# A two-layer hybrid diffusion step: modulation vectors made from raw fp32 weights with two columns moving, in six places of the schedule

## Chip, cores, metric

One core of one Trainium2 chip. The metric is the device time of one launch in microseconds; the time of before is the median of 3 runs.

## What is computed

Two groups of tokens (512 latent, 128 context; width 1024) go through two layers. What matters here is the modulation: six vectors a layer for each of two conditions, by which every normalised token and every residual is scaled and shifted.

```
mod_ctx = (silu(c_ctx) @ w_mod[l] + b_mod[l])[None, None, :]
mod_lat = (silu(c) @ w_mod[l] + b_mod[l])[:, None, :]
shift1, scale1, gate1, shift2, scale2, gate2 = jnp.split(mod, 6, axis=-1)
h = rms_norm(x, lp["g_norm1"]) * (1 + scale1) + shift1
mixed, ctx_t = token_mixing(h, lp, lam_init, ctx)
x = x + gate1 * mixed
h = rms_norm(x, lp["g_norm2"]) * (1 + scale2) + shift2
x = x + gate2 * expert_choice_ffn(h, lp["w_router"], lp["w_e_gate"], lp["w_e_up"], lp["w_e_down"])
```

w_mod is 2 x 1024 x 6144 fp32, 50.3 MB: 96 blocks of 128 x 1024 (512 KB), eight for each of the 12 vectors. token_mixing is one input projection, four attention branches with gates, and an output projection; the ffn gives each of 16 experts the 64 + 16 tokens that score highest in its column.

## The kernel before, in words

All of it is one program with an instruction list for each engine, ordered by hand; semaphores hold them together. Large matmuls are exact to fp32 by splitting: ScalarE writes the high half of a weight block (split_high, line 1023), VectorE the low half (split_low, line 1312), and TensorE makes three fp32r products of them (three, lines 465 to 467). Weights come through a ring of 8 slots, 16 in the experts (SyncE's fill, line 515; the experts' matrix, line 589). The small products of attention (scores, line 809; values, line 837) take their operands raw in fp32. Transposes are TensorE products with the identity (lines 620, 936, 939, 949, 981).

**Modulation** comes first, for both layers. For each of 12 vectors (q = 6 l + s) eight blocks are loaded (line 522), split, and used as the moving operand against the two conditions, split in four columns (mod_rows, lines 639 to 642): 512 columns a matmul. ScalarE copies the rows out (line 1041), a product with pair_sum adds the halves and the bias (line 652), VectorE copies that, for a scale vector as (1 + s) times the norm's gain (lines 1358, 1360), and GpSimd stores it in DRAM (mod_store, line 1771). Every norm and residual later loads what it needs broadcast to 128 partitions (mod_in, line 1780; gate1_b and gate2_b). TensorE waits for the last sum before layer 0.

**A layer** then runs: norm 1, tile by tile (rms line 1064, stats lines 1378 to 1394, norm_turn line 620), each tile followed by W_in's part D for it; parts Aq and Akv; 80 attention units with the other projections spread between them; the output projection with the residual and norm 2; the router's logits; then a gap in which VectorE makes the softmax and the top-k (lines 1634 to 1655) while TensorE only turns the affinities (line 936) and the results (line 939) and waits; the gather of the first expert's rows (line 1914), their turn (rows_turn, line 949), and 16 experts, 14 of them in a loop. GpSimd scatters each expert's rows into x in DRAM (line 1923). At the turn of the layers the last scatter, the load of x and norm 1's first statistics lie in a row, and TensorE waits.

What sets the order around the change: SyncE's one list of fills; TensorE's list; ScalarE's and VectorE's lists of splits; GpSimd's list of stores, loads and gathers.

Of the kernel before, what the change touches and what calls it, by code (L numbers as in the profile page):

```python
# [38 lines left out]
N_MOD = 6 * D // NW  # L39
CH_MOD = NQ * N_MOD * L  # L40
# [6 lines left out]
N_CHUNKS = CH_MOD + L * CH_LAYER  # L47
# [165 lines left out]
def chunk_no(l, c):  # L213

    return CH_MOD + l * CH_LAYER + c


def width_of(g):

    c = (g - CH_MOD) % CH_LAYER  # L220
    if CH_MOD <= g < N_CHUNKS:
        for pc in STREAM:
            if pc[0] == "W" and CHUNK0[pc] <= c < CHUNK0[pc] + NQ:
                return W_IN[pc[1]][1]
    return NW


def plan_ring():
# [4 lines left out]
    for g in range(N_CHUNKS):  # L233
        e = (g - CH_MOD) % CH_LAYER - CH_DENSE if g >= CH_MOD else -1
# [13 lines left out]

def hybrid_step(nc, x_prompt, x_sample, cache_diff_k, cache_diff_v, cache_na_k, cache_na_v, cache_swa_k,
# [7 lines left out]
    with ctx:  # L259
# [103 lines left out]
        csT = sb("csT", [P, KD, 4], F32R)  # L363
        modrow = U[0:5, 2048:4096].rearrange("p (b n) -> p b n", b=2)
        modsum = U[0:2, 4096:6144].rearrange("p (b n) -> p b n", b=2)
        g_row = U[0:2, 6144:7168]
        pair_sum = sb("pair_sum", [5, 2])
# [25 lines left out]
        bm_full = [sem(f"bm_full{i}") for i in range(2)]  # L393
        cs_ready, pair_ready = sem("cs_ready"), sem("pair_ready")
        mod_row, mod_sum = sem("mod_row"), sem("mod_sum")
        mod_out = [sem(f"mod_out{i}") for i in range(2)]
        g_row_in = sem("g_row_in")
        eps_set, sq_done = sem("eps_set"), sem("sq_done")
        gain_in = [sem(f"gain_in{i}") for i in range(2)]
        sum_ready = sem("sum_ready")  # L400
# [41 lines left out]
        N_CONST = 6  # L442
# [59 lines left out]
        def _(sp):  # L502
            sp.dma_start(ident[:, :], k_ident).then_inc(const_in, 16)
            with nc.allow_non_contiguous_dma("columns of small vectors"):
                sp.dma_start(cT[:, 0, :], c_ctx.rearrange("(k p) -> p k", p=P)).then_inc(const_in, 16)
                sp.dma_start(cT[:, 1, :], c[0].rearrange("(k p) -> p k", p=P)).then_inc(const_in, 16)
# [9 lines left out]

            for g in range(CH_MOD):
                q, k = divmod(g, KD)
                l, s = divmod(q, 6)
                if g >= RING:  # L520
                    sp.wait_ge(ring_used, g - RING + 1)
                sp.dma_start(ring[:, g % RING, :, :].rearrange("p h n -> p (h n)"),
                             w_mod[l, k * P:(k + 1) * P, s * D:(s + 1) * D]).then_inc(ring_full[g % RING], 16)
            for l in range(L):
                if l:


                    sp.wait_ge(lg_full, l)
                    sp.wait_ge(on_ready, T * l)
                row = lambda a: a.rearrange("(a n) -> a n", a=1)  # L530
# [10 lines left out]
                for dst, src in small:  # L541
                    sp.dma_start(dst, src).then_inc(small_in, 16)
                for dst, src in [
# [9 lines left out]
                ]:  # L553
                    sp.dma_start(dst, src).then_inc(small_in, 16)
# [9 lines left out]
                for kind, i in STREAM:  # L564
                    if kind == "W":
                        dense(w_in[l], *W_IN[i])
                    elif kind == "G":
# [7 lines left out]
                def matrix(w, n, g, i=None):  # L575

                    for k in range(KD):
# [7 lines left out]
                        if i is None and SLOT[g + k] == 13:  # L585
                            sp.wait_ge(norm_tr, 2 * T * (2 * l + 2))
# [23 lines left out]
        def _(pe):  # L610
# [13 lines left out]

            pe.wait_ge(const_in, 16 * N_CONST)
            pe.wait_ge(cs_ready, 4)
            pe.wait_ge(pair_ready, 2)

            def mod_rows(q):

                for k in range(KD):
                    g = KD * q + k
                    pe.wait_ge(low_dve, g + 1)
                    if k == 0 and q >= 2:
                        pe.wait_ge(mod_row, q - 1)
                    for h in range(2):
                        b = 2 * (q % 2) + h
                        if k:
                            mm(bank(b)[0:2, :], csT[:, k, 0:2], low[:, g % RING, h, :], start=False, stop=False, skip_group_check=True)
                        ins = mm(bank(b)[0:4, :], csT[:, k, :], high[:, g % HIGH, h, :], start=(k == 0), stop=(k == KD - 1))  # L640
                        if k == 0:
                            ins = mm(bank(b)[0:2, :], csT[:, k, 0:2], low[:, g % RING, h, :], start=False, stop=False, skip_group_check=True)
                    ins.then_inc(ring_used, 1)

            def mod_tail(q):

                pe.wait_ge(mod_row, q + 1)
                pe.wait_ge(bm_full[q % 2], 16 * (q // 2 + 1))
                if q >= 2:
                    pe.wait_ge(sum_ready, q - 1)  # L650
                for h in range(2):
                    ins = mm(bank(4 + 2 * (q % 2) + h)[0:2, :], pair_sum[:, :], modrow[:, q % 2, h * NW:(h + 1) * NW], start=True, stop=True)
                ins.then_inc(mod_sum, 1)

            for q in range(L * 6):
                mod_rows(q)
# [1344 lines left out]
```

## Time and profile before

| | us |
|---|---|
| median of 3 runs | 2970.03 (2969.05 to 2973.06) |
| profiled execution, whole | 2971.26 |
| profiled execution, span of its instructions | 2969.3 |
| TensorE busy | 2683.4 (90%) |
| VectorE busy | 1972.7 (66%) |
| ScalarE busy | 1587.9 (53%) |
| GpSimd busy | 465.1 (16%) |
| chain of waits: share of TensorE | 77% |
| mean granted TensorE clock | 0.963 of 2.4 GHz |

The span is one execution from its first to its last instruction; 1.96 us of its time lie around it. Matmuls are pipelined and their ends are modelled, so where they follow each other the distance of their starts tells more than the duration of one. PE is TensorE, PEld its weight loads, DVE VectorE, ACT ScalarE, POOL GpSimd, SP SyncE. PEclk is the granted share of 2.4 GHz: 1.00, or 0.50 for 1.2 GHz.

### The profile page before, as it was taken

How to read it: one execution, taken by the hardware profiler on the slowest of the kernel's cores; microseconds unless marked ns; L12 is line 12 of the kernel's file. 1: busy time of each engine (PE TensorE's matmuls, PEld its weight loads, DVE VectorE, ACT ScalarE, POOL GpSimd, SP SyncE). 2: the span in 40 equal slices, each digit the busy share in tenths (PEclk: the TensorE clock that was granted, in tenths of full speed). 3: DMA queues.
4: the chain of work that ended last, by engine and by line, in shares of the span. 5: the costliest groups of instructions: out<-in, count | busy, mean ns of one | idle time of the engine just before them, and what ended most of it. 6: DMA issues, size and time to landing. Idle time of an engine off the chain costs nothing.

```text
span 2969.3 us, 40730 instructions
## 1 busy us (share of the span) xinstructions
PE 2683.4 (90%) x13616; PEld 1914.1 (64%) x13616; DVE 1972.7 (66%) x3045; ACT 1587.9 (53%) x2302; POOL 465.1 (16%) x363
## 2 busy tenths in 40 slices
PE   6889999999995899999979989998999499999994
PEld 1267777777774566666648777777777366666662
DVE  7863366444437799999966346643435699999994
ACT  6743444333323677777753444433422387777773
POOL 1003000221210121111111100031122112212101
PEclk9889999999997899999989999999999699999997
DMA  9931111121333899999972211121124399999994
GB/s 363 363 130 56 38 45 43 43 71 36 121 133 121 293 383 375 378 385 381 381 256 79 74 33 37 36 79 36 57 100 168 116 367 384 379 378 381 374 386 139
DMA packets 191305, 593.75 MB, mean 200 GB/s; under 512 B 23753, under 2 KB 33799, under 8 KB 191175
## 3 DMA queue, kind: packets, MB, share of 16 engines
q1 hardware_dynamic: 171638, 527.66, 48.0%
q0 software_dynamic: 19536, 64.38, 7.4%
q8 instruction: 79, 1.29, 0.2%
q14 instruction: 52, 0.42, 0.0%
HBM read 566.73 MB, written 25.23 MB: 199 GB/s over the span
## 4 chain that ended last, share of the span: by engine, by line
PE 77%; DVE 8%; issue 5%; ACT 5%; DMA 3%; POOL 0%; SPq 0%; ACTq 0%; DVEq 0%; POOLq 0%
PE bank L465 21%; PE bank L467 20%; PE bank L466 20%; PE bank L837 4%; PE bank L809 4%; PE bank L827 2%; DVE low L1312 2%; ACT high L1023 2%; DMA ring<-in_w_mod 2%; DVE st L1557 1%; PE bank L981 1%; PE bank L949 1%; PE bank L640 1%; DVE sigr L1487 1%; DVE att L1392 1%
## 5 line engine op out<-in xcount | busy, mean ns | idle before, releaser
L1023 ACT ACTIVATE high<-ring 128x1024 fp32r<-128x1024 f32 (+1 forms) x1008 | 1056.2, 1052 | 422.4 <-PE bank L467 372.8
L1710 DVE TENSOR_TENSOR low<-ring,high 128x1024 fp32r<-128x1024 f32 x736 | 880.3, 1220 | 72.6 <-ACT high L1023 70.9
L465 PE MATMUL bank<-high,hT_high 128*128 128x512 f32 (+2 forms) x1280 | 519.5, 406 | 25.6 <-ACT sigr L1092 13.6
L466 PE MATMUL bank<-low,hT_high 128*128 128x512 f32 (+2 forms) x1280 | 484.2, 378 | 0.0
L467 PE MATMUL bank<-high,hT_low 128*128 128x512 f32 (+2 forms) x1280 | 482.9, 377 | 0.0
L1312 DVE TENSOR_TENSOR low<-ring,high 128x1024 fp32r<-128x1024 f32 (+2 forms) x272 | 323.2, 1209 | 139.1 <-ACT high L1023 137.9
L465 PE MATMUL bank<-high,xeT_high 128*80 128x512 f32 x1024 | 407.3, 398 | 2.1 <-DVE xeT_low L1317 2.1
L467 PE MATMUL bank<-high,xeT_low 128*80 128x512 f32 x1024 | 404.9, 395 | 0.0
L466 PE MATMUL bank<-low,xeT_high 128*80 128x512 f32 x1024 | 404.6, 395 | 0.0
L1193 ACT ACTIVATE att<-bank,st 128x640 f32<-128x640 f32 (+3 forms) x200 | 136.5, 683 | 351.1 <-DVE st L1562 256.3
L465 PEld LDWEIGHTS bank<-high,hT_high 128*128 128x128 f32 x1280 | 242.9, 190 | 79.0 <-ACT sigr L1092 18.2
L467 PEld LDWEIGHTS bank<-high,hT_low 128*128 128x128 f32 x1280 | 241.7, 189 | 47.6
L466 PEld LDWEIGHTS bank<-low,hT_high 128*128 128x128 f32 x1280 | 243.2, 190 | 32.0
L1557 DVE TENSOR_REDUCE st<-bank 128x1 f32<-128x640 f32 (+3 forms) x200 | 136.6, 683 | 116.9 <-PE bank L809 114.5
L465 PE MATMUL bank<-high,hidT_high 128*80 128x512 f32 x512 | 204.6, 400 | 10.6 <-DVE hidT_low L1317 8.9
L467 PEld LDWEIGHTS bank<-high,xeT_low 128*80 128x80 f32 x1024 | 152.2, 149 | 85.2 <-issue 1.8
L465 PEld LDWEIGHTS bank<-high,xeT_high 128*80 128x80 f32 x1024 | 152.3, 149 | 83.7 <-DVE xeT_low L1317 2.6
L466 PEld LDWEIGHTS bank<-low,xeT_high 128*80 128x80 f32 x1024 | 152.7, 149 | 80.8 <-issue 1.4
L466 PE MATMUL bank<-low,hidT_high 128*80 128x512 f32 x512 | 203.5, 397 | 0.0
L467 PE MATMUL bank<-high,hidT_low 128*80 128x512 f32 x512 | 202.9, 396 | 0.0
L1923 POOL DMA_INDIRECT x_resid<-oTr,idx_s x32 | 90.6, 2831 | 701.0 <-DVE oTr L1673 631.9
L1582 DVE TENSOR_SCALAR U<-bank,st 128x64 f32<-128x64 f32 x120 | 34.1, 284 | 212.6 <-PE bank L837 211.5
(240 smaller groups left out, 3386.8 us busy)
## 6 DMA issues: line engine op xcount, KB each, us to landing
ring<-in_w_e_gate SPq DMA_DIRECT2D x256, 512.0 KB, 6.0
ring<-in_w_e_up SPq DMA_DIRECT2D x256, 512.0 KB, 6.7
ring<-in_w_e_down SPq DMA_DIRECT2D x256, 512.0 KB, 6.5
ring<-in_w_mod SPq DMA_DIRECT2D x96, 512.0 KB, 6.5
ring<-in_w_gate SPq DMA_DIRECT2D x64, 512.0 KB, 4.8
ring<-in_w_in SPq DMA_DIRECT2D x24, 512.0 KB, 3.8
ring<-in_w_branch SPq DMA_DIRECT2D x16, 512.0 KB, 5.9
ring<-in_w_out SPq DMA_DIRECT2D x16, 512.0 KB, 4.5
```

The costliest lines, as they stand in the source:

```text
L465: nc.tensor.matmul(out, lhs[0], rhs_high, start=start, stop=False)
L466: nc.tensor.matmul(out, lhs[0], rhs_low, start=False, stop=False)
L467: return nc.tensor.matmul(out, lhs[1], rhs_high, start=False, stop=stop)
L809: ins = mm(ps[p % 2][:, col:col + w], qT[r0:r0 + rn, b, un["m"] * P:(un["m"] + 1) * P], kT[r0:r0 + rn, b, a:a + w], start=True, stop=True)
L827: ins = tr(dst, prob[:, un["passes"][0] % 4, i * P:(i + 1) * P], ident[:, :])
L837: ins = mm(bank(6, P, P + HD), probT[:, ui % 2, i * P:(i + 1) * P], v_src(un, kb), start=(i == 0), stop=(i == len(un["kb"]) - 1))
L1023: A(high[:, HSLOT[g], :, 0:w], ring[:, SLOT[g], :, 0:w], ACT.Copy).then_inc(high_done, 1)
L1193: A(prob[:, p % 4, 0:w], ps[p % 2][:, 0:w], ACT.Exp, bias=negm[:, p % 8:p % 8 + 1], scale=SCALE[un["br"]], accum_out=sm[:, p % 8:p % 8 + 1 ...
L1312: V.tensor_tensor(low[:, SLOT[g], :, 0:w], ring[:, SLOT[g], :, 0:w], high[:, HSLOT[g], :, 0:w].bitcast(F32), ALU.subtract).then_inc(low_dv ...
L1557: then(V.tensor_reduce(mx[:, c8:c8 + 1], S[:, 0:w], AX.X, ALU.max))
L1710: V.tensor_tensor(low[:, SLOT[ahead], :, :], ring[:, SLOT[ahead], :, :], high[:, HSLOT[ahead], :, :].bitcast(F32), ALU.subtract).then_inc( ...
L1923: pool.indirect_dma_start(out=x_dram, out_offset=bass.IndirectOffsetOnAxis(ap=idx_s[:, e, 0:1], axis=0), in_=ybuf[0:CAP, e, :], in_offset= ...
```

## The change

The modulation no longer goes through the ring. A block of w_mod is loaded raw into one of 12 places of 128 x 1024 (seven in U, one in sigr, four in M) and is the **stationary** operand, in eight pieces of 128 x 128, plain fp32; what moves is the condition's two columns csf[:, k, :]. The result is a vector in columns, [128, 2 x 8] in PSUM, to which one product adds the bias. ScalarE copies it to mcol; for a scale vector GpSimd makes (1 + s) times the gain on it; TensorE turns it into rows, ScalarE copies those, and GpSimd stores them in two DMAs. The 96 splits on ScalarE and VectorE, the split conditions, pair_sum and its products are gone.

The twelve vectors are made in places: three before norm 1 of layer 0; two between its tiles, four blocks a tile; four in layer 0's router gap (three before the top-k's results are turned, one before the first expert's rows); at the turn of the layers one before norm 1 and one between its tiles, two blocks a tile; one in layer 1's router gap. The first six blocks of a gap stand before the turn of the affinities. gate2_b is loaded behind the first gathers, and VectorE waits for it before the expert loop.

```diff
+VECTORS = [(0, 1), (0, 0), (0, 2), (0, 4), (0, 3),
+           (1, 1), (1, 0), (0, 5), (1, 2),
+           (1, 4), (1, 3), (1, 5)]
+MOD_BANK = [4, 6, 4, 6, 4, 0, 5, 0, 5, 6, 4, 5]
+GAINS = [n for n, (_, s) in enumerate(VECTORS) if s in (1, 4)]
+MOD_PLACE = {"front": range(0, 5), ("gap", 0): range(5, 9), "turn": range(9, 11), ("gap", 1): range(11, 12)}
...
+            sp.dma_start(b_rows[:, :], b_mod.rearrange("l (r p) -> (l r) p", p=P)).then_inc(first_in, 16)
+            for w, g_norm in enumerate((g_norm1, g_norm2)):
+                sp.dma_start(g_rows[w * L * KD:(w + 1) * L * KD, :], g_norm.rearrange("l (r p) -> (l r) p", p=P)).then_inc(first_in, 16)
...
+            def mod_fill(c):
+                n, k = divmod(c, KD)
+                l, s = VECTORS[n]
+                if MOD_FREE[c] is not None:
+                    sp.wait_ge(mod_used, MOD_FREE[c])
+                sp.dma_start(mod_slot[MOD_SLOT[c]], w_mod[l, k * P:(k + 1) * P, s * D:(s + 1) * D]).then_inc(mod_full[MOD_SLOT[c]], 16)
...
+                        if l and i == "D":
+                            sp.wait_ge(ring_used, chunk_no(l, 0))
+                            for k in range(3, 2 * KD):
+                                mod_fill(MOD_NO[1, 4] * KD + k)
...
                         if i is None and SLOT[g + k] == 13:
+                            sp.wait_ge(x_new, T * (l + 1))
+                            for j in range(2):
+                                mod_fill(MOD_PLACE["gap", l][0] * KD + j)
+                            sp.wait_ge(xn_ready, T * (2 * l + 2))
+                            for j in range(2, 6):
+                                mod_fill(MOD_PLACE["gap", l][0] * KD + j)
                             sp.wait_ge(norm_tr, 2 * T * (2 * l + 2))
...
                 matrix(w_e_up, 0, g0 + CH_GATE0)
+                for j in range(6, KD * len(MOD_PLACE["gap", l])):
+                    mod_fill(MOD_PLACE["gap", l][0] * KD + j)
...
+            def mod_chunk(c):
+                n, k = divmod(c, KD)
+                l, s = VECTORS[n]
+                cols = bank(MOD_BANK[n], 0, 2 * KD).rearrange("p (g b) -> p g b", g=2)
+                if k == 0:
+                    if n >= 2:
+                        pe.wait_ge(mod_rows, n - 1)
+                    r0 = (6 * l + s) * KD
+                    own = ident[0:L * 6 * KD, r0:r0 + KD].rearrange("p (g b) -> p g b", g=1).broadcast_to([L * 6 * KD, 2, KD])
+                    mm(cols, b_rows[:, :], own, start=True, stop=False, skip_group_check=True)
+                pe.wait_ge(mod_full[MOD_SLOT[c]], 16 * MOD_FILLS[c])
+                for b in range(KD):
+                    ins = mm(cols[:, :, b], mod_slot[MOD_SLOT[c]][:, b * P:(b + 1) * P], csf[:, k, :],
+                             start=False, stop=(k == KD - 1), skip_group_check=True)
+                ins.then_inc(mod_used, 1)
...
+            def mod_turn(n):
+                pe.wait_ge(mod_cols, n + 1)
+                tr(bank(MOD_BANK[n], P, 2 * P)[0:2 * KD, :], mcol[:, :], ident[:, :]).then_inc(mod_turned, 1)
+            for n in range(3):
+                mod_chunks(n, 0, KD)
+                mod_turn(n)
...
                     if m < T - 1:
                         norm_turn(q1, m + 1, 0)
+                        share = 2 * len(woven)
+                        for i in range(m * share, (m + 1) * share):
+                            mod_chunk(woven[i // KD] * KD + i % KD)
                     pe.wait_ge(norm_low, 2 * (T * q1 + m + 1))
                     dense_tile(("W", "D"), m)
...
+                n0 = MOD_PLACE["gap", l][0]
+                mod_chunks(n0, 0, 6)
                 pe.wait_ge(aff_ready, l + 1)
...
                 ins.then_inc(affT_tr, 1)
+                mod_chunks(n0, 6, KD)
+                mod_turn(n0)
+                for n in MOD_PLACE["gap", l][1:3]:
+                    mod_chunks(n, 0, KD)
+                    mod_turn(n)
                 pe.wait_ge(top_ready, l + 1)
...
+                for n in MOD_PLACE["gap", l][3:]:
+                    mod_chunks(n, 0, KD)
+                    mod_turn(n)
                 pe.wait_ge(topT_ready, l + 1)
                 rows_turn(0, 16 * (NE // 2 * l + 1))
...
+            def mod_gain_cols(n):
+                pool.wait_ge(mod_gain, GAINS.index(n) + 1)
+                l, s = VECTORS[n]
+                r0 = (L * (s // 3) + l) * KD
+                then(G.tensor_scalar(mcol[:, :], mcol[:, :], 1.0, None, ALU.add))
+                cols = mcol[:, :].rearrange("p (g b) -> p g b", g=2)
+                own = gcol[:, r0:r0 + KD].rearrange("p (g b) -> p g b", g=1).broadcast_to([P, 2, KD])
+                G.tensor_tensor(cols, cols, own, ALU.mult).then_inc(mod_cols, 1)
...
+                early = MOD_PLACE["gap", 0][0:2] if l == 0 else []
+                for n in early:
+                    if n in GAINS:
+                        mod_gain_cols(n)
+                    mod_store(n)
                 gather(0, NE * l + 1)
                 gather(1, NE * l + 2)
+                mod_store(MOD_NO[l, 5])
+                pool.wait_ge(mod_out, 32 * (MOD_NO[l, 5] + 1))
+                pool.dma_start(gate2_b[0:CAP_S, :], mod_dram[l, 1:2, 5 * D:6 * D].broadcast_to([CAP_S, D])).then_inc(gate2_in, 16)
+                pool.dma_start(gate2_b[CAP_S:CAP, :], mod_dram[l, 0:1, 5 * D:6 * D].broadcast_to([CAP_P, D])).then_inc(gate2_in, 16)
```

## Rows read from the trace of the kernel before

**Rows 1.** Busy time by stretch: modulation, experts of layer 0 (columns in the first line)

```profile
core 0: us, PE busy (x) PEld busy (x) DVE busy (x) ACT busy (x) POOL busy (x), PEclk, DMA share, GB/s
0.00:160.00 160.00, 127.47 (x425) 32.28 (x426) 125.51 (x121) 111.03 (x122) 18.17 (x39) 0.91 0.96 360
...
974.00:1542.00 568.00, 558.58 (x2553) 359.50 (x2552) 515.65 (x552) 436.67 (x477) 98.41 (x29) 0.99 0.99 365
```

**Rows 2.** Groups (count | busy us, mean ns | idle before), 0 to 170 us: low halves

```profile
L1312 DVE TENSOR_TENSOR low<-ring,high 128x1024 fp32r<-128x1024 f32 x96 | 113.6, 1216 | 25.0 <-ACT high L1023 24.4
```

**Rows 3.** Timeline (start us, length us, what, [idle before]): first split, norm 1, part Aq

```profile
9.39 1.06 ACT L1023 ACTIVATE high<-ring 128x1024 fp32r<-128x1024 f32 x1 [0.71 <-DMA ring<-in_w_mod]
...
185.43 1.03 PE L620 MATMUL bank<-ident,att 128*128 128x128 f32 x8
...
190.84 1.04 PE L620 MATMUL bank<-ident,att 128*128 128x128 f32 x8
...
206.19 0.28 PE L465 MATMUL bank<-high,hT_high 128*128 128x256 f32 x1
```

**Rows 4.** Timeline, TensorE: one unit of probabilities times values, and what follows

```profile
301.03 1.22 PE L837 MATMUL bank<-M,att 128*128 128x64 f32 x10
302.09 0.27 PE L785 MATMUL bank<-ident,sigr 128*96 128x128 f32 x1
```

**Rows 5.** Timeline, weight loads: 378 us (clock 1.2 GHz), 1658 us (clock 2.4 GHz)

```profile
378.36 0.34 PEld L465 LDWEIGHTS bank<-high,hT_high 128*128 128x128 f32 x1
378.58 0.33 PEld L466 LDWEIGHTS bank<-low,hT_high 128*128 128x128 f32 x1
...
1658.37 0.19 PEld L465 LDWEIGHTS bank<-high,hT_high 128*128 128x128 f32 x1
1658.49 0.19 PEld L466 LDWEIGHTS bank<-low,hT_high 128*128 128x128 f32 x1
```

**Rows 6.** Busy time by stretch, columns as rows 1: where the clock falls and rises

```profile
370.00:376.60 6.60, 4.79 (x36) 3.55 (x37) 5.84 (x16) 4.87 (x11) 0.77 (x2) 1.00 0.54 158
376.60:380.00 3.40, 3.40 (x16) 2.60 (x13) 2.85 (x6) 1.53 (x4) 0.35 (x1) 0.51 0.22 83
929.50:936.00 6.50, 4.51 (x63) 3.92 (x61) 1.09 (x1) 2.87 (x6) 0.00 (x0) 0.99 0.57 230
936.00:980.00 44.00, 7.72 (x27) 4.74 (x28) 31.09 (x70) 8.98 (x11) 5.32 (x2) 0.50 0.07 19
1534.00:1547.00 13.00, 8.37 (x37) 5.06 (x35) 4.48 (x5) 2.70 (x3) 1.39 (x1) 1.00 0.39 96
1547.00:1568.00 21.00, 4.84 (x20) 4.43 (x21) 7.92 (x10) 7.89 (x14) 4.86 (x9) 0.51 0.68 238
```

**Rows 7.** Timeline, TensorE, and line L939: the two router gaps

```profile
933.98 0.23 PE L918 MATMUL bank<-ident,sigr 16*128 16x16 f32 x1 [0.20 <-ACT sigr L1227]
...
972.76 1.30 PE L949 MATMUL bank<-ident,U 80*128 80x80 f32 x8 [9.40 <-DMA U<-x_normed,idx_g]
...
2323.54 0.23 PE L918 MATMUL bank<-ident,sigr 16*128 16x16 f32 x1 [0.20 <-ACT sigr L1227]
2330.65 1.24 PE L936 MATMUL bank<-ident,lg 128*16 128x128 f32 x5 [6.88 <-DVE lg L1642]
...
L939 PE MATMUL bank<-ident,sigr x2: 242/242/242, 963.1 to 2352.6; 16*80 16x16 f32 x2
```

**Rows 8.** Timeline, TensorE: turn of the layers, first matmul of part Aq

```profile
1562.23 1.94 PE L620 MATMUL bank<-ident,att 128*128 128x128 f32 x8 [19.87 <-DVE att L1394]
...
1592.63 0.28 PE L465 MATMUL bank<-high,hT_high 128*128 128x256 f32 x1
```

**Rows 9.** Lines L1771 and L1780: a vector's store, and its broadcast back

```profile
DMA to landing us min/median/max: 1.7/5.3/6.1
...
DMA to landing us min/median/max: 5.1/7.9/14.1
```

**Rows 10.** Timeline: transposes of expert rows; group: small POOL operations

```profile
991.65 0.72 PE L949 MATMUL bank<-ident,U 80*128 80x80 f32 x8
...
L1748 POOL TENSOR_TENSOR oTr<-U,rope 128x128 f32<-128x128 f32 x32 | 14.6, 455 | 26.8 <-ACT U L1084 24.9
```

More of the change, by code:

```diff
@@ L247, with plan_mods @@
 LOOP_FILLS = 2 * CH_EXP // RING_E
+VECTORS = [(0, 1), (0, 0), (0, 2), (0, 4), (0, 3),
+           (1, 1), (1, 0), (0, 5), (1, 2),
+           (1, 4), (1, 3), (1, 5)]
+MOD_NO = {v: n for n, v in enumerate(VECTORS)}
+MOD_BANK = [4, 6, 4, 6, 4, 0, 5, 0, 5, 6, 4, 5]
+GAINS = [n for n, (_, s) in enumerate(VECTORS) if s in (1, 4)]
+MOD_PLACE = {"front": range(0, 5), ("gap", 0): range(5, 9), "turn": range(9, 11), ("gap", 1): range(11, 12)}
+MOD_SLOTS = ["U0", "U1", "U2", "U3", "U4", "U5", "U6", "S0", "M0", "M1", "M2", "M3"]
+def plan_mods():
+    slot, fills, free = [], [], []
+    count, last = {}, {}
+    order = {"front": ["U0", "U1", "U2", "U3", "U4", "U5", "U6"], "turn": ["U0", "U1", "U2", "U3", "U4", "U5", "U6"]}
+    for place, vectors in MOD_PLACE.items():
+        last = {}
+        names = order.get(place, ["U5", "U6", "M0", "M1", "M2", "M3"])
+        for i in range(KD * len(vectors)):
+            if place == "turn":
+                name = "S0" if i == 2 else names[(i - (i > 2)) % len(names)]
+            else:
+                name = names[i % len(names)]
+            count[name] = count.get(name, 0) + 1
+            slot.append(name)
+            fills.append(count[name])
+            free.append(None if name not in last else last[name] + 1)
+            last[name] = len(slot) - 1
+    return slot, fills, free
+MOD_SLOT, MOD_FILLS, MOD_FREE = plan_mods()
 def hybrid_step(nc, x_prompt, x_sample, cache_diff_k, cache_diff_v, cache_na_k, cache_na_v, cache_swa_k,
@@ L529, in _ @@
                     sp.wait_ge(on_ready, T * l)
+                    sp.wait_ge(xe_tr, 2 * NE * l)
+                    sp.wait_ge(top_ready, l)
+                    for k in range(3):
+                        mod_fill(MOD_NO[1, 4] * KD + k)
                 row = lambda a: a.rearrange("(a n) -> a n", a=1)
@@ L621, in turn4 @@
                 ins.then_inc(done, 1)
[L625 to L656, printed above, removed]
-                if q:
-                    mod_tail(q - 1)
@@ L662, in _, with mod_chunks @@
+            def mod_chunks(n, a, b):
+                for k in range(a, b):
+                    mod_chunk(n * KD + k)
+            def mod_turn(n):
[4 more added lines that the diff above has]
+                mod_turn(n)
             for l in range(L):
@@ L739, in qm @@
                     ins.then_inc(qm_full, 1)
+                after_woven = woven[-1] + 1
                 norm_turn(q1, 0, 0)
@@ L1115, in ct_out @@
                     ins.then_inc(ct_ev, 1)
+                woven = [MOD_NO[0, 4], MOD_NO[0, 3]] if l == 0 else [MOD_NO[1, 3]]
                 rms(q1, 0)
+                mod_evac(woven[0] - 1)
                 for m in range(T):
@@ L1280, in _ @@
                     split_high(g0 + j)
+                for n in MOD_PLACE["gap", l]:
+                    mod_evac(n)
                 rows_high(0, 2 * NE * l)
```

225 lines of the change are left out of this document (113 added, 112 removed).

## Prediction

> **What bounds the kernel now.** I read the stretches by stage first [rows 1]. In the first 160 us the 96 blocks of w_mod come in at 360 GB/s with the DMA engines 0.96 busy, VectorE is busy 125.5 us and TensorE 127.5: the modulation is bound by its transfers, with VectorE close behind, and it is wholly serial with the rest. VectorE's share is mostly the low half of each block (113.6 us for 96, [rows 2]). Norm 1 follows, woven with part D of W_in, and part Aq starts at 206.19 [rows 3]. The experts (974 to 1542) are bound by TensorE and DMA together (0.98 and 0.99) and give nothing back. Between them TensorE waits in three places: from 934 and from 2323.8 for the router's top-k [rows 7], and 19.87 us at the turn of the layers [rows 8]. These are the cover that the change wants to use. The clock is at 1.2 GHz in all three [rows 6].
>
> **The price of the new operation.** A block of 128 x 1024 is now eight stationary operands of 128 x 128, raw fp32, with two columns moving. The nearest row is attention's P times V, raw fp32, 128 x 128 stationary, 64 columns moving: ten records in 1.22 us for the five products of one unit, two records each, and the next operation starts 1.06 after the first [rows 4], so they follow each other every 0.106 us. Two columns can't shorten that if the weight load sets it, and it does: the loads follow each other every 0.11 to 0.12 us at 2.4 GHz, and at 1.2 GHz the second comes 0.22 after the first [rows 5]. So between the two rows (0.112) a block costs 16 x 0.112 = 1.79 us at 2.4 GHz and 16 x 0.217 = 3.47 us at 1.2. Bounds: below, transposes of 80 rows load 128 columns every 0.069 us (eight in 0.72, [rows 10]), 1.1 us a block, so that the transfer, 0.524 MB at 360 GB/s or 1.46 us, would bound; above, loads that don't overlap at all, 16 x 0.33 = 5.3 us. I take the cadence of raw fp32, which is the same form.
>
> The Trainium skill (TensorE: Matmul & The Clock Gate, section LDWEIGHTS) gives a load of 128 columns as 107 ns and names no dependence on the clock. The trace agrees at 2.4 GHz and not at 1.2, where it shows 0.217; by the page's figure a block would be 1.7 us everywhere, and the kernel would come out as in the second rival.
>
> **Which clock.** The decision of this case. In 370 to 376.6 TensorE was busy 4.79 us of 6.6 and its weight loads 3.55, more than half of the time, and the clock still fell to 1.2 GHz for the next 3.4 us; in 929.5 to 936 (narrow router matmuls, 4.51 busy of 6.5) it fell too [rows 6]. The loads didn't hold it. With two columns the array streams far less than in either. So I take 1.2 GHz in every stretch made of such products, with the rest of the transition as the rows show it: after dense work ends at 1542.3 the clock is high until 1547, some 4 to 5 us, and after dense work starts at 974 it is low until about 980, 5 to 7 us [rows 6].
>
> **Part by part**, against the profiled execution (span 2969.3, time 2971.3; the median of the runs, 2970.0, is 1.2 lower).
>
> Front, three vectors. The first block is there at 9.39 [rows 3]; the six first loads, two of them new, are no more than before. 24 x 3.47 = 83.3; three bias products and the turn of the gains, some 1.0; behind each vector TensorE waits for the columns' copy, and for the gain vector also for two POOL operations (0.46 each for 128 x 128, [rows 10]): estimates of 3.0 + 0.8 + 0.8. First turn of norm 1 at 98.3. Its gains are stored after vector 2 at 69, land 5.3 later and come back 8 to 14 later [rows 9], 83 to 89, then 3 us of statistics: ready, but only by 6 us. The transfers (24 blocks at 1.46) are twice as fast as TensorE and hidden. The splits of 96 blocks are gone and save nothing by themselves.
>
> Between norm 1's tiles, 16 blocks. Without them a tile takes 5.41 us (185.43 to 190.84, [rows 3]), 0.87 of it the turn, 4.53 the matmuls. With four blocks between: about 4 us at 2.4 GHz do 2.3 blocks, the other 1.7 take 5.9; then the matmuls run low for about 5 us and need 7.0; with the turn 17.9. The first tile is all low: two turns 3.5, 13.9, 7.0 = 24.4; then 3 x 17.9 and the last 4.5: 82.6. Aq starts at 180.9 instead of 206.2: **-25**.
>
> Router gap 0, 32 blocks. TensorE is free from 934.2 and turned the first expert's rows at 972.76 [rows 7]. Now six blocks stand before the turn of the affinities, 18 more before the turn of the top-k, eight more before the rows. 32 x 3.47 = 111, less 1 for the first 2 us at full clock; four bias products 1.6; four waits 3.0 + 3 x 0.8; the turns 1.5. The rows start at 1052.7: **+80**. VectorE's top-k (22 us) lies under it, and so does the gather, behind the last eight blocks. The queues: SP issues the last 26 blocks behind the expert's fills and is never late at one block per 3.5 us; POOL has two stores before the gather, done by 1022.
>
> Turn of the layers, eight blocks before the norm and eight woven. TensorE is free at 1542.4. 2.8 blocks at full clock, then 5.2 x 3.47 = 18; bias and gain wait 3.4: first turn at 1569 instead of 1562.2. The transfers of five blocks wait for the last expert, then share the queues with the scatter and x; that is about 7 us of transfer under 26 us of TensorE. Woven, two blocks a tile: first tile 3.5 + 6.9 + 7.0 = 17.4, three at 0.9 + 4.5 + 5.5 = 10.9, the last 4.5: 54.6, against 30.4 (1562.23 to 1592.63, [rows 8]). Together **+31**.
>
> Router gap 1, eight blocks. Six stand before the turn of the affinities: 2323.8 + 20.8 + 0.4 - 1 = 2344, against 2330.65: **+13**. The other two lie under the top-k. VectorE now waits for gate 2's broadcast before its expert loop; store, 5 us, and load, 8, end some 3 us after the gather, while the first matrix (10 us) is split ahead: nothing. If that cover were gone, 3 us a layer.
>
> Sum: -25 + 80 + 31 + 13 = +99, 2971.3 + 99 = 3070, of which a few us lie in my waits; I say **3068**.
>
> **Rivals.** *1. The clock keeps what it has.* In front nothing raises it (3.47), but after dense work it holds at 2.4. Front and tiles: 98.3 + 24.4 + 3 x 12.6 + 4.5 = 165, -41; gap 0: 57.3 + 8.5 after 934.2, +27; turn +14; gap 1 +4. Sum +4: 2975. Against it stands the fall at 376.6, for it that branch A's loads there have 32 rows of the 128.
>
> *2. Faster: every block costs 1.79 us.* The mechanism is a clock that weight loads alone raise and hold, or loads that don't follow the clock. Front: 9.4 + 43 + 5.6 = 58; tiles 1.7 + 22.7 + 2.6 + 28.6 = 55.6, Aq at 113.6, -92.6; gap 0 +27; turn 0 + 14; gap 1 +4. Sum -47: 2924. The time moves by 86 us per us of block between this and the forecast, so it decides from 2.33 us a block, 0.146 a record: below, the kernel is faster. With transfers as the bound (1.46) it is -75, 2896. For it stands that a busy TensorE was at 2.4 GHz in most of the trace [rows 1]; against it rows 5 and 6. The Trainium skill (same page, Part 1) says that activity releases the throttle, and in Part 4 that transposes don't count as busy in the same way; whether loads count it doesn't say. If they did, this rival would hold, and no stretch of this trace has loads alone.
>
> *3. The change isn't what it says.* If the compiler makes one record of a product with two columns, a block is 1.74 us even at 1.2 GHz, and the time is that of rival 2. The rows of the same form show two.
>
> **How the numbers follow.** Forecast 0.70, rival 1 0.10, rival 2 with its floor and rival 3 0.18, something else that is slower 0.02. The forecast's own range is 3010 (the clock stays up through most woven blocks and half of a gap) to 3120 (a record every 0.25, waits of 2 us a vector more). The range for 8 in 10 reaches from the forecast down over rival 1: 2950 to 3120; rival 2 is left out. 0.2% is 6 us, about what a measurement of this kernel can tell from none. Rival 1 lies near that edge: its 0.10 goes 0.02 to faster, 0.04 to same, 0.04 to slower. Faster 0.20, same 0.04, slower 0.76.
>
> **What would show it.** In the profile after: the granted clock of the first 90 us near 0.5 and the new matmuls' records 0.21 to 0.22 apart; Aq's first matmul near 181; the router gap of layer 0 about 118 us long, TensorE busy in it with the new line; the first turn of layer 1 some 26 us after the last expert; the second gap 13 longer. A clock of 1.0 in front, or records 0.11 apart in the gaps, makes the prediction wrong, and with both it is faster.

## The result: 3.1% slower, and the profile after

The changed kernel takes 3063.20 us (median of 4 runs, 3062.31 to 3065.36) against 2969.54 us for the kernel before in the same comparison (4 runs). The ratio is 1.0314, 95% interval 1.0298 to 1.0329. The prediction was 3068, slower. The profiled execution took 3062.31 us, with a span of 3060.4.

The page's busy part, its chain of waits (one line cut out of it) and the group of the new products in the kernel after:

```profile
PE 2871.5 (94%) x14757; PEld 2202.0 (72%) x14757; DVE 1844.0 (60%) x2922; ACT 1481.9 (48%) x2206; POOL 462.2 (15%) x367
...
PE bank L501 21%; PE bank L503 20%; PE bank L502 20%; PE bank L715 10%; PE bank L919 4%; PE bank L891 4%; PE bank L909 2%; ACT high L1116 1%; DVE low L1419 1%; PE bank L693 1%; PE bank L1038 1%; PE bank L1073 1%; DVE st L1637 1%; DVE sigr L1567 1%; DVE att L1472 1%
...
L715 PE MATMUL bank<-csf,U 128*128 128x2 f32 x1136 | 217.4, 328 | 0.6 <-DMA U<-in_w_mod 0.6
```

Line 715 is the product with two moving columns. It holds 10% of the chain that ended last and waits for data 0.6 us in all: where it stands it is the bound, and its weights are there before it needs them.

The timeline of TensorE in front (start us, length us, what, [idle before]) answers to [rows 3]:

```profile
8.46 27.47 PE L715 MATMUL bank<-csf,U 128*128 128x2 f32 x128 [0.60 <-DMA U<-in_w_mod]
36.96 0.38 PE L726 MATMUL bank<-ident,mcol 128*16 128x128 f32 x1 [1.03 <-POOL mcol L1844]
...
65.60 27.45 PE L715 MATMUL bank<-csf,U 128*128 128x2 f32 x128
93.32 0.38 PE L726 MATMUL bank<-ident,mcol 128*16 128x128 f32 x1 [0.28 <-ACT mcol L1133]
93.49 1.91 PE L693 MATMUL bank<-ident,att 128*128 128x128 f32 x8
98.27 1.97 PE L693 MATMUL bank<-ident,att 128*128 128x128 f32 x8 [2.86 <-DVE att L1474]
```

One vector of eight blocks is 128 records in 27.45 us, so 3.43 us a block and 0.214 a record, the cadence of weight loads at 1.2 GHz [rows 5]. The first turn of norm 1 comes at 93.49; part Aq starts at 179.53 where it was 206.19 [rows 3]. Busy time by stretch (us, then busy us of PE, PEld, DVE, ACT and POOL, PEclk, DMA share, GB/s) answers to [rows 1, 6]:

```profile
93.00:181.00 88.00, 84.86 (x437) 83.13 (x437) 18.96 (x26) 16.55 (x37) 3.58 (x8) 0.81 0.27 84
181.00:911.00 730.00, 684.79 (x3875) 551.62 (x3874) 350.98 (x808) 271.65 (x562) 110.22 (x117) 0.99 0.24 78
911.00:1027.00 116.00, 113.09 (x527) 110.82 (x527) 29.77 (x68) 9.28 (x19) 11.28 (x14) 0.50 0.43 133
1027.00:1597.00 570.00, 561.54 (x2605) 364.52 (x2604) 515.96 (x552) 436.20 (x475) 100.52 (x30) 0.99 1.00 368
1597.00:1670.00 73.00, 67.90 (x353) 66.27 (x354) 19.84 (x26) 16.53 (x35) 8.81 (x15) 0.67 0.41 148
2399.00:2460.00 61.00, 36.69 (x211) 33.40 (x210) 31.90 (x70) 12.30 (x18) 7.58 (x6) 0.56 0.25 83
```

In the first router gap (911 to 1027) the loads are busy 110.8 of 116 us and the granted clock is 0.50, the 1.2 GHz level. The DMA engines are at 0.43. This row is the core of the result: TensorE is full, at half its clock, with nothing else near a limit.

| step | before | after | difference | predicted |
|---|---|---|---|---|
| start of part Aq, layer 0 | 206.2 | 179.5 | -26.7 | -25 |
| Aq to the router's last logits turn | 728 | 729 | +1 | 0 |
| router gap 0, to the turn of the rows | 38.8 | 113.2 | +74.4 | +80 |
| experts of layer 0 | 569.6 | 567.3 | -2.3 | 0 |
| turn of the layers, to part Aq | 50.3 | 83.1 | +32.8 | +31 |
| router gap 1 | 38.5 | 50.1 | +11.6 | +13 |

A gap is counted from the start of the logits' last turn to the start of the turn of the first expert's rows. The rows sum to +91; the spans differ by 91.1 (3060.4 and 2969.3), and the stretches that the table leaves out (layer 1 from Aq to its logits, its experts) are the same within 0.2.

### The profile page after: what moved, and what is told of

It reads as the page before. It is cut to its first block, busy times and chain, and to the rows that moved or that the text cites. A ratio compares the mean times of both kernels' runs of the same rounds, so it can differ in the third digit from the quotient of the medians.

```text
span 3060.4 us, 42686 instructions
## 1 busy us (share of the span) xinstructions
PE 2871.5 (94%) x14757; PEld 2202.0 (72%) x14757; DVE 1844.0 (60%) x2922; ACT 1481.9 (48%) x2206; POOL 462.2 (15%) x367
## 4 chain that ended last, share of the span: by engine, by line
PE 84%; DVE 6%; issue 5%; ACT 4%; DMA 1%; POOL 0%; SPq 0%; ACTq 0%; DVEq 0%; POOLq 0%
PE bank L501 21%; PE bank L503 20%; PE bank L502 20%; PE bank L715 10%; PE bank L919 4%; PE bank L891 4%; PE bank L909 2%; ACT high L1116 1%; DVE low L1419 1%; PE bank L693 1%; PE bank L1038 1%; PE bank L1073 1%; DVE st L1637 1%; DVE sigr L1567 1%; DVE att L1472 1%
## 5 line engine op out<-in xcount | busy, mean ns | idle before, releaser
L1116 ACT ACTIVATE high<-ring 128x1024 fp32r<-128x1024 f32 (+2 forms) x912 | 956.5, 1052 | 375.6 <-PE bank L503 372.1
L501 PE MATMUL bank<-high,hT_high 128*128 128x512 f32 (+2 forms) x1280 | 527.1, 412 | 25.2 <-ACT sigr L1192 13.6
L502 PE MATMUL bank<-low,hT_high 128*128 128x512 f32 (+2 forms) x1280 | 491.5, 384 | 0.0
L503 PE MATMUL bank<-high,hT_low 128*128 128x512 f32 (+2 forms) x1280 | 489.4, 382 | 0.0
L1419 DVE TENSOR_TENSOR low<-ring,high 128x1024 fp32r<-128x1024 f32 (+2 forms) x176 | 208.7, 1202 | 191.6 <-ACT high L1116 191.1
L715 PE MATMUL bank<-csf,U 128*128 128x2 f32 x1136 | 217.4, 328 | 0.6 <-DMA U<-in_w_mod 0.6
L715 PEld LDWEIGHTS bank<-csf,U 128*128 128x128 f32 x1136 | 217.3, 300 | 0.9 <-DMA U<-in_w_mod 0.7
```

The costliest lines, as they stand in the source:

```text
L501: nc.tensor.matmul(out, lhs[0], rhs_high, start=start, stop=False)
L502: nc.tensor.matmul(out, lhs[0], rhs_low, start=False, stop=False)
L503: return nc.tensor.matmul(out, lhs[1], rhs_high, start=False, stop=stop)
L715: ins = mm(cols[:, :, b], mod_slot[MOD_SLOT[c]][:, b * P:(b + 1) * P], csf[:, k, :], start=False, stop=(k == KD - 1), skip_group_check=True)
L1116: A(high[:, HSLOT[g], :, 0:w], ring[:, SLOT[g], :, 0:w], ACT.Copy).then_inc(high_done, 1)
L1419: V.tensor_tensor(low[:, SLOT[g], :, 0:w], ring[:, SLOT[g], :, 0:w], high[:, HSLOT[g], :, 0:w].bitcast(F32), ALU.subtract).then_inc(low_dv ...
```

## The experiments

Two questions: is the price of a block set by the clock, and is the loss TensorE's own work rather than transfers or places.

### Wider moving operands: 128, 64 and 32 columns

```diff
-        csf = sb("csf", [P, KD, 2])
+        csf = sb("csf", [P, KD, 3 * KD - 1])
...
-                    ins = mm(cols[:, :, b], mod_slot[MOD_SLOT[c]][:, b * P:(b + 1) * P], csf[:, k, :],
+                    moving = csf[:, k, KD - 1 - b:3 * KD - 1 - b].rearrange("p (r n) -> p r n", r=1).broadcast_to([P, reps, 2 * KD])
+                    ins = mm(outs, mod_slot[MOD_SLOT[c]][:, b * P:(b + 1) * P], moving,
```

The window of 16 columns puts the two results where block b wants them and adds zero elsewhere; it is moved 8, 4 or 2 times over, so what is computed beyond the two results is zeros and copies. The tile `csf` is zero but for the two columns. Loads, places and waits are the same, but for one wait at the start until `csf` is zeroed.

> Every product of the modulation moves 128 columns in place of two: the sixteen-column zero-padded window of the vectors eight times over, into 128 output columns of which the first sixteen are the result. Weight loads, transfers, places and waits are those of the changed kernel. Theory (a block costs 3.43 us because two moving columns leave the clock at 1.2 GHz): the array now streams, the granted clock is 1.0 in most of the front and of the gaps, a block falls to about 1.8 us (16 records of 0.112), the first turn of norm 1 comes near 58, gap 0 near 66 us instead of 113, and the time is near 2924 us, faster than the kernel before (2970). Rival A (a load-bound record follows the other at 0.214 us whatever moves, or the clock is low for another reason): front and gaps as in the changed kernel, time 3063. Rival B (a product of 128 raw fp32 columns costs more than its load, say 0.2 us a record even at 2.4 GHz): clock 1.0, but the time stays near 3050.

> As the run with 128 columns, but the window four times, 64 columns moving. Theory: half the streaming of 128 columns; the weight load still sets the cadence, so what comes out is the clock alone. If 64 columns hold the clock: as with 128, near 2924. If they leave it low in the front and hold it only for a while behind dense work: between 2940 and 3063. A rival (the record's cost is the load at a clock that doesn't matter): 3063 as with two columns.

> As before with 32 columns moving. Theory: too little streams; a record stays at 0.214 us and the time is within 10 us of 3063. If the number of moving columns doesn't matter and only that they are more than two does, it comes out with the run of 128 columns.

Measured: 128 columns 2938.21 us (2937.14 to 2939.18; ratio to the kernel before 0.9893, 0.9877 to 0.9910), 64 columns 3007.54 (four runs, 2980.30 to 3038.54; the ratio, 1.0104, 1.0021 to 1.0188, is of the three shorter ones), 32 columns 3057.90 (two runs; 1.0295, 1.0274 to 1.0316). One edit that only adds columns nobody needs turns 3.1% slower into 1.1% faster. TensorE's timeline with 128 columns, in front and in router gap 0:

```profile
25.44 14.47 PE L720 MATMUL bank<-csf,U 128*128 128x128 f32 x128
40.19 0.28 PE L731 MATMUL bank<-ident,mcol 128*16 128x128 f32 x1 [0.27 <-ACT mcol L1139]
40.30 0.39 PE L716 MATMUL bank<-ident,b_rows 96*128 96x128 f32 x2
44.51 16.20 PE L720 MATMUL bank<-csf,U 128*128 128x128 f32 x128 [3.82 <-DMA U<-in_w_mod]
60.98 0.28 PE L731 MATMUL bank<-ident,mcol 128*16 128x128 f32 x1 [0.27 <-ACT mcol L1139]
61.10 1.04 PE L695 MATMUL bank<-ident,att 128*128 128x128 f32 x8
...
868.52 7.32 PE L720 MATMUL bank<-csf,M 128*128 128x128 f32 x64
```

A vector is 14.47 us, a block 1.81, a record 0.113. The first vector, from 7.86 on, takes 16.21 us with no dense work ahead of it, so it begins slower and these products raise the clock by themselves. Beside them stand the stretches of the same kernel, gap 0 and the turn of the layers:

```profile
846.00:916.00 70.00, 66.78 (x611) 65.08 (x610) 31.71 (x70) 12.48 (x23) 11.28 (x14) 0.99 0.80 266
1486.00:1552.00 66.00, 52.32 (x361) 51.03 (x360) 19.36 (x25) 16.97 (x35) 7.21 (x15) 0.87 0.47 174
```

The granted clock in gap 0 is 0.99 where it was 0.50, and the same weight loads take half the time. Part Aq starts at 123.1 (-83.1 against before), gap 0 is 62.3 us (+23.5), the turn of the layers to part Aq 74.0 (+23.8), gap 1 42.3 (+3.8): -32.0, with the experts of layer 0 at -3 and the rest at +1; the spans differ by 34.0. Both rivals of that run fall. The time is 14 us over the 2924 that was expected: Aq is 10 us late, with waits of 3.82 for vector 2's blocks and 3.83 for the second tile, and the turn 10, where TensorE has 27.4 us without dense work before the norm and not 20.

With 64 columns the profiled execution (2992.82 us) shows the two levels side by side: a vector in front, half a vector in gap 0, and half a vector in gap 1.

```profile
65.79 27.52 PE L720 MATMUL bank<-csf,U 128*128 128x64 f32 x128
...
913.49 7.31 PE L720 MATMUL bank<-csf,M 128*128 128x64 f32 x64
...
2338.31 13.86 PE L720 MATMUL bank<-csf,M 128*128 128x64 f32 x64
```

A vector in front, where no dense work had run, takes 27.52 us. Half a one behind dense work takes 7.31 in gap 0, where the granted clock is 1.00 throughout (897 to 959), and 13.86 in gap 1, where it falls to the low level within 3 us of the first block:

```profile
2336.00:2352.00 16.00, 16.00 (x79) 16.00 (x78) 3.92 (x8) 6.37 (x8) 0.00 (x0) 0.51 0.29 96
```

So in gap 0 the clock stayed at the level it had, which is the mechanism of the prediction's rival 1, and in gap 1 of the same execution it did not; what decides between the two at 64 columns stays open. The four runs of this kernel lie 58 us apart, and their mean granted clock falls as their time grows (0.978 at 2980 us, 0.972, 0.963, 0.957 at 3038). Both gaps at the low clock are 59 us longer than both at the high one (113.2 and 62.3, 50.1 and 42.3). Only one run has a trace, so that the gaps are the cause is likely and not shown. With 32 columns a vector in front is 27.49 us (at 65.05), and gap 0, by stretch, is that of the kernel after, at 0.50:

```profile
911.00:1027.00 116.00, 113.09 (x526) 110.59 (x527) 29.43 (x68) 9.07 (x18) 11.28 (x14) 0.50 0.43 132
```

### One product of eight in the gaps and at the turn

```diff
-                for b in range(KD):
+                for b in range(1 if n in (5, 6, 7, 8, 9, 11) else KD):
```

> Leaves out seven of eight products of each weight block of the vectors made in the two router gaps and at the layer turn (their values are then wrong); the loads, the slots, the bias products, the turns and every wait stay. Theory (the gaps are longer by TensorE's own products): gap 0 (last turn of the logits to the first dense work of the experts) falls from 113 us to 39 to 45, gap 1 from 49.9 to 39 to 41, the turn of the layers loses some 9 + 9 us (idle part 25.7 to about 20, stage 57.4 to about 48, of which nothing for layer 0's own woven vectors), and the time is 3063 - 72 - 10 - 40 = about 2945 us. Rival (the gap is as long as the block transfers and the round of slots, that share the queues with the experts' first matrices): gap 0 stays over 80 us, 32 blocks x 1.46 us and waits, and the time stays over 3010.

Measured: 2979.36 us in one run, 34 above the expectation. Gap 1 is 38.7 us, as expected. Gap 0 is 40.9 us from the last logits turn to the turn of the rows (910.11 to 950.98, after 113.2), within 2.1 us of the kernel before [rows 7], with all 32 blocks still loaded. TensorE in the gap:

```profile
934.49 0.58 PE L715 MATMUL bank<-csf,U 128*128 128x2 f32 x2 [0.66 <-DMA U<-in_w_mod]
935.98 0.58 PE L715 MATMUL bank<-csf,M 128*128 128x2 f32 x2 [0.91 <-DMA M<-in_w_mod]
936.99 0.58 PE L715 MATMUL bank<-csf,M 128*128 128x2 f32 x2 [0.42 <-DMA M<-in_w_mod]
938.26 0.59 PE L715 MATMUL bank<-csf,M 128*128 128x2 f32 x2 [0.69 <-DMA M<-in_w_mod]
...
950.98 1.27 PE L1038 MATMUL bank<-ident,U 80*128 80x80 f32 x8
```

Now each block waits for its transfer, one every 1.2 us or so: that is the floor which transfers set, a third of the 3.43 us that TensorE takes. So 72 of the 74 us by which gap 0 had grown were the products alone.

The miss is at the turn of the layers. From the last expert product (1519.71) to the first turn of the norm (1546.36) it is 26.6 us; the kernel after has 25.7. The stage behind it, to part Aq, is 55.9 (57.4 in the kernel after). Under one us came of what was expected at the turn: seven of eight products of the vector ahead of the norm are out, and nothing is won. The expectation's sum took 40 us there, though its own terms were some 6 for the idle part and 9 for the stage; by those the time would have been about 2966 us and the miss 13, not 34.

### What else fills the turn: the transfers

The DMA issues of the turn's stretch (the last figure is the median us from issue to landing), first in the kernel before (1542 to 1563), then in the kernel after (1589 to 1615):

```profile
att<-x_resid POOLq DMA_DIRECT2D x5, 512.0 KB, 11.1
M<-mod_rows POOLq DMA_DIRECT2D x2, 512.0 KB, 7.1
oTr<-mod_rows POOLq DMA_DIRECT2D x2, 512.0 KB, 9.0
x_resid<-oTr,idx_s POOLq DMA_INDIRECT x1, 5.1
```

```profile
U<-in_w_mod SPq DMA_DIRECT2D x12, 512.0 KB, 7.3
att<-x_resid POOLq DMA_DIRECT2D x5, 512.0 KB, 14.9
M<-mod_rows POOLq DMA_DIRECT2D x2, 512.0 KB, 9.9
oTr<-mod_rows POOLq DMA_DIRECT2D x2, 512.0 KB, 11.5
x_resid<-oTr,idx_s POOLq DMA_INDIRECT x1, 9.6
```

Twelve blocks are issued in that window, not only the five of the vector ahead of the norm: seven of the woven vector's follow (its eighth comes after it). The scatter takes 9.6 us instead of 5.1 and the gain rows 9.9 and 11.5 instead of 7.1 and 9.0. Two runs cut those transfers to 128 of the 1024 columns, on top of the products left out:

```diff
-                sp.dma_start(mod_slot[MOD_SLOT[c]], w_mod[l, k * P:(k + 1) * P, s * D:(s + 1) * D]).then_inc(mod_full[MOD_SLOT[c]], 16)
+                w = P if n == 9 and k >= 3 else D
+                sp.dma_start(mod_slot[MOD_SLOT[c]][:, 0:w], w_mod[l, k * P:(k + 1) * P, s * D:s * D + w]).then_inc(mod_full[MOD_SLOT[c]], 16)
```

The second run has `n == 9 and k >= 3 or n == 10`, and it also leaves out seven of eight products of the woven vector (10), which the first makes in full.

> As the run with one of eight products left out of seven, and in addition five of the eight blocks of the vector made ahead of layer 1's norm are loaded with 128 of their 1024 columns (64 KB in place of 512), the ones that are issued behind the last expert. Values are wrong in the same vectors. Theory (those five transfers share the DMA engines with the scatter of the last expert, the tiles of x and the gain rows, which is why TensorE's idle time at the turn did not fall when its products were left out): from the last expert product to the first turn of the norm falls from 26.6 us to 20 to 21 (19.9 in the kernel before), the scatter's landing from 9.07 us to near 6, and the time from 2979 to near 2973. Rival (the wait is in ACT's order, where the copy of the vector's columns stands behind the statistics, or in POOL's): it stays at 26 to 27.

> As the run with seven of eight products left out, with all twelve blocks that are issued behind the last expert (five of the vector ahead of layer 1's norm, seven and the last of the one woven into it) loaded with 128 of their 1024 columns, and seven of eight products of the woven vector left out too. Values of those vectors are wrong. With five of the twelve cut the idle time at the turn fell from 26.6 to 22.9 us; theory (transfers): with all twelve cut it is 20 to 21 us (19.9 in the kernel before), the scatter takes 5 to 6.5 us to the issue behind it in place of 8.1 to 8.3, and the stage from the first turn of the norm to part Aq is near 31 us. Rival (order of ACT or POOL): 22 us or more.

Measured, one run each: with five cut the idle time falls from 26.6 to 22.9 us (2977.42 us in all), with all twelve cut to 19.3 (2952.01), under the 19.87 of the kernel before [rows 8]. The idle time ends before the first woven product, so it is the transfers that it answers to; of the 25 us between the two runs' times only 3.6 are idle time, and 22 are the stage behind it, where the woven products are out. The first of the two runs missed its range (20 to 21) by 2 us, having cut five of twelve. The scatter came back only in the second. Its issues, 1518.5 to 1537.8:

```profile
U<-in_w_mod SPq DMA_DIRECT2D x12, 64.0 KB, 2.0
mod_rows<-modsum POOLq DMA_DIRECT2D x2, 4.0 KB, 7.5
x_resid<-oTr,idx_s POOLq DMA_INDIRECT x1, 5.2
```

The stage from there to Aq is 34.5 us (1537.80 to 1572.30) and not the 31 expected. The eighth of the woven products that is left in, with its bias and turn, is the likely rest: the norm's third turn comes 9.4 us behind the second and the next two 5.9 us apart, where the kernel before has 6.8 and 5.4. The rival, ACT's or POOL's order, falls for the idle time: both orders were the same in all three runs.

### The places undone

```diff
-MOD_PLACE = {"front": range(0, 5), ("gap", 0): range(5, 9), "turn": range(9, 11), ("gap", 1): range(11, 12)}
+MOD_PLACE = {"front": range(0, 12), ("gap", 0): range(0), "turn": range(0), ("gap", 1): range(0)}
...
-            for n in range(3):
+            for n in range(12):
                 mod_chunks(n, 0, KD)
                 mod_turn(n)
```

The steps of SyncE, ScalarE and GpSimd follow in the same order.

> The run with 128 moving columns, but all twelve vectors made at the start, before norm 1, in the order of the list; nothing between the tiles, in the gaps or at the turn. It undoes the places and keeps the new operation at full clock. Theory (a block is 1.79 us on TensorE wherever it stands, and a gap hides what fits in it): 12 x 14.4 us and waits put the first turn of norm 1 at 180 to 186, part Aq at 208 to 215 (206.19 in the kernel before), gaps and turn as in the kernel before (38.8, 19.9 and 38.3 us), time near 2979 us: the places are worth some 41 us of 2938. Rival (the places cost as much in contention and waits as they hide): the time is within 10 us of 2938.

> The changed kernel with its two moving columns, all twelve vectors made at the start. Theory: 12 x 27.44 us (3.43 a block) and waits, first turn of norm 1 near 342, part Aq near 372, +166 against the kernel before, gaps and turn as before it: 3137 us. So the places would be worth some 74 us even in the changed kernel, and the loss is all in the price of the block. Rival (the loss is in the places: gaps made longer, queues shared): 3063 or less, since every gap is back at its old length. Second rival (a long stretch of nothing but such products raises the clock in the end): first turn under 300.

Measured: 3000.37 us with 128 columns (2998.20 to 3003.09; 1.0091, 1.0075 to 1.0108), and 3152.44 with two (3151.16 to 3156.18; 1.0609, 1.0592 to 1.0627). They are 21 and 15 us over what was expected. TensorE's timeline in each, 128 columns first:

```profile
178.52 14.47 PE L704 MATMUL bank<-csf,U 128*128 128x128 f32 x128
193.27 0.28 PE L715 MATMUL bank<-ident,mcol 128*16 128x128 f32 x1 [0.27 <-ACT mcol L1114]
202.68 1.97 PE L679 MATMUL bank<-ident,att 128*128 128x128 f32 x8 [9.13 <-DVE att L1455]
```

```profile
320.77 27.45 PE L699 MATMUL bank<-csf,U 128*128 128x2 f32 x128
348.49 0.38 PE L710 MATMUL bank<-ident,mcol 128*16 128x128 f32 x1 [0.28 <-ACT mcol L1108]
357.87 1.97 PE L677 MATMUL bank<-ident,att 128*128 128x128 f32 x8 [9.00 <-DVE att L1448]
```

Nine of these are a new wait: ScalarE splits part D and takes the norm's statistics only behind the copies of the last vector, since its order was moved with the rest. The other 6 to 12 us are in my sum, which gave a vector 14.4 and 27.44 us and its bias and waits too little (a vector begins every 15.1 and 28.2 us). After 320 us of nothing but two-column products a vector still takes 27.45 us, so the second rival (the clock rises in the end) falls.

With the kernels that keep the places, this makes a table of the two parts of the change (us; before is 2969.5 to 2971.6 in these comparisons):

| | all in front | by place |
|---|---|---|
| two columns, 1.2 GHz | 3152.4 | 3063.2 |
| 128 columns, 2.4 GHz | 3000.4 | 2938.2 |

The places are worth 89 us at the low clock and 62 at the high one, 9 of each for that new wait. The loss is not in them: it is the price of the block, 125 us of it with the places.

### Other orders with 128 columns

Both versions start from the run with 128 columns. The first loads vector 2 earlier; the second takes the statistics of the second tile earlier and loads the last four woven blocks only when x's first tile has landed. Both put four woven blocks ahead at the turn, and this is that edit:

```diff
                     mod_chunks(MOD_NO[1, 4], 0, KD)
+                    pe.wait_ge(y_ready, NE * l + 1)
+                    mod_chunks(MOD_NO[1, 3], 0, 4)
                     mod_turn(MOD_NO[1, 4])
```

> The run with 128 moving columns, with two things of order changed. Vector 2's blocks are loaded right behind vector 1's, ahead of the constants and of part D's chunks: TensorE waited 3.8 us for them from 40.7. And at the turn of the layers four of the eight woven blocks are put before the turn of vector 9's columns, where TensorE waited 9.1 us: one woven block a tile is left instead of two. Theory: 3.8 us less in front, and 4 x 1.79 = 7 us less in the tiles of layer 1, of which a part goes to transfers that come earlier: 2938 - 8 = 2930 (2927 to 2934). Rival (the wait for the norm's gain rows and x only grows by what is taken away): within 3 us of 2938.

> The run with 128 moving columns, with three things of order. At the turn of the layers four woven blocks stand before the turn of vector 9's columns (as in the last run, where the two stages together fell from 69.4 to 62.6 us); the last four blocks there are loaded only when x's first tile has landed; and ACT takes the statistics of norm 1's second tile before it copies vector 2's columns, for which TensorE waited 3.8 us at 62. The loads of vector 2 are back in their old place (ahead of part D's chunks they made ACT's splits and the first turn of the norm later, from 61.1 to 66.7). Theory: 3.8 + 6.9 + 1 less than 2938: 2927 us (2924 to 2931). Rival (the second tile waits for something that ACT's order doesn't move): 2931.

Measured: 2934.60 us for the first (2932.78 to 2936.30; ratio 0.9874, 0.9857 to 0.9890), 2929.08 for the second (2924.74 to 2935.22; 0.9854, 0.9837 to 0.9870). The first is just outside its range, the second inside. The turn gives what was expected: from the last expert product to part Aq it is 74.0 us with 128 columns alone, 67.2 and 64.1 in these two (the 69.4 and 62.6 of the expectations end 4.6 us earlier, at the turn of the woven vector's columns). In front nothing was won. Vector 2's earlier loads made part D's chunks late and with them ScalarE's order: Aq starts at 126.2 against 123.1. The other order of ScalarE took the wait of 3.8 us away from the second tile, and in the traced execution it came back behind it, for blocks still on their way (first product of part D at 76.04, with 128 columns alone 75.81). That execution, 2935.22 us, is also the slowest of its four; it spent 736.0 us from Aq to the logits of layer 0, where the run with 128 columns spent 728.6 and nothing was changed. The intervals of 0.9893, 0.9874 and 0.9854 overlap between neighbours; the last is 9 us below the first in the medians. TensorE's timeline at the turn of the second version:

```profile
1512.34 0.28 PE L733 MATMUL bank<-ident,mcol 128*16 128x128 f32 x1 [0.72 <-POOL mcol L1858]
1513.61 1.07 PE L697 MATMUL bank<-ident,att 128*128 128x128 f32 x8 [0.99 <-DVE att L1488]
```

With 128 columns alone the first wait was 9.13 us and the second 3.32.

## Why the prediction was right

**The price of a record, 0.217 at 1.2 GHz.** Right: 0.214 over 128 records. It was read from the weight loads of the dense products [rows 5], of another form, and holds for two columns. At 2.4 GHz the 0.112 of the prediction stands beside 0.113. There is no third price: at 1.2 GHz a vector takes 27.45, 27.49 and 27.52 us with 2, 32 and 64 columns moving, so what moves doesn't set it, and the loads are busy for 110.8 of 116 us of gap 0.

**The clock.** Right, and it was the decision: 0.50 in gap 0, and 0.214 a record in front. (The clock column prints 1.00 for the stretch from 0 to 93 us, but its records begin only at 119; the spacing is what tells there.) The inference from [rows 6], that loads busy for more than half of a stretch hadn't held the clock, was sound. The run with 128 columns shows what was only argued: the same loads at 0.113 when more is moved. The Trainium skill (TensorE: Matmul & The Clock Gate, section LDWEIGHTS) gives a load of P columns P / 1.2 ns and no second figure for the other clock; that is 107 ns for 128 and, as an estimate, 1.7 us a block in both kernels. The trace is near that in the run with 128 columns (1.81) and not in the changed kernel (3.43). Rival 2 had priced such a block at 2924 us: 2938 was measured with 128 columns, and its terms -93, +27, +14 and +4 came out at -83, +23.5, +24 and +4, with -2 elsewhere. It was the sum of another kernel, right to 14 us.

**Front and tiles, -25.** Right (-26.7) with two errors that cancel in part. The gain vector's wait was sized at 3.0 us and measured 1.03, the other waits 0.8 and 0.28; with the smaller record that puts the first turn at 93.5 and not 98.3. The tiles then took 86.0 us to part Aq, not 82.6: the sum had no term for the second tile, for which TensorE waits 2.86 us (at 98.27).

**Router gap 0, +80.** The mechanism right, the size 6 us off: 32 blocks at 3.43 are 109.8 and not 111, and the waits of 1.0 and 3 x 0.27, 1.8 us in all, had been sized at 5.4. That the top-k, the gather and the queues lie under it is shown by the run with one product of eight, where the gap is 40.9.

**Turn of the layers, +31.** The size was right (+32.8: +5.8 before the first turn and +27.0 in the tiles, where +6.8 and +24.2 were forecast; the tiles again wait 2.86 us for the second), one step wrong: "The transfers of five blocks wait for the last expert, then share the queues with the scatter and x; that is about 7 us of transfer under 26 us of TensorE." It is twelve blocks, and they are hidden by a hair only: they lengthen the scatter and the gain rows until the norm's input is as late as TensorE's blocks. In the kernel after the norm's first tile is ready at 1614.40 (the add begins at 1613.18, 1.22 long) and the turn of the gain columns, behind the eight blocks, starts at 1614.54. Two chains end together, so taking one away (one of eight products) gained nothing. The sum had counted only TensorE's, and that it came out is in part luck: a slightly later scatter would have lengthened the turn, as it does with 128 columns, where TensorE's eight blocks are done after 14.6 us and the norm's first turn still comes at 27.4.

**Router gap 1, +13.** Right, +11.6: six blocks stand before the affinities, two lie under the top-k.

**Rivals 1 and 3.** Rival 1 (a high clock is kept) doesn't hold for two columns: in gap 0 the clock is 0.50 from 910.9 on, 2.0 us after the first block begins. Rival 3 (one record for a product) doesn't either: 128 records a vector are two for each of 64 products.

## What to carry to other kernels

When an operation that streams long rows is replaced by one that is nearly all weight loads, price it at the low clock of its own trace, wherever it stands, and look for a row in which loads alone were busy. If it comes out at 1.2 GHz, moving more columns than needed can cost nothing and buy the clock: here 128 for two halved the price of the block, while 32 gained nothing for it and 64 only in some places. And before an idle stretch is filled, list every transfer that the filling sets off, to the end of the queue's program and not of the piece at hand; then ask whether two chains will end together.

## What the runs showed that was not expected

A raw fp32 product of 128 x 128 by 128 columns takes no longer than its weight loads: 14.47 us for 128 records at 2.4 GHz, 0.113 each, beside 0.12 for the loads of [rows 5]. With 64 columns a vector took 27.52 us in front, and half a one 7.31 in gap 0 and 13.86 in gap 1 of the same execution, and the executions lay 58 us apart, so one time says little of that kernel. And a scatter of 80 rows took 5.1 us alone and 9.6 with twelve block loads in flight, though those were issued on another queue; it was 8.8 with seven of full size.
